# Summing V for the last two token tiles from the whole table instead of from gathered rows

## The edit

Tiles 0 to 2 gather V as before. For tiles 3 and 4 no V row is gathered. Instead each tile gets a dense weight matrix of all 16,384 experts by 128 tokens in SBUF (64 KB per partition, laid over buffers that are free by then). An expert number is split into a high part (block, 0 to 127) and a low part (row in the block). For each token, DVE makes a 128x128 matrix (pick by block) that holds the weight where the block fits, POOL one (pick by row) that holds 1 where the row fits, and PE multiplies them, which gives that token's weights by row and block. Four tokens form a batch; ACT moves a batch from PSUM with the read in order and the write strided. Tile 3's batches lie between units 262 and 317, tile 4's after the last dot product. Then the V table is loaded once, block after block, by 128 transfers of 0.52 MB, and each block is multiplied with the weights of both tiles, into `acc` and `xps`. V gathers run one to each U up to 256, then one to every second U.

```diff
+def v_before(n):
+    lag, steady = GROUP + LAG, 2 * PICKS
+    if n <= lag:
+        return 0
+    if n <= lag + steady:
+        return n - lag
+    return min(GATHERED * PICKS, steady + (n - lag - steady) // 2)
...
+BUILD_FROM, BUILD_UNITS, SUM_AT = 262, 56, 300
...
+            def second_keys(t, b):
...
+                for i in range(BATCH):
+                    at = slice(BATCH * b + i, BATCH * b + i + 1)
+                    last = nc.gpsimd.tensor_scalar(second_hot[number % 2][:, i, :], gap[:, :], low[t][:, at], None, ALU.is_equal)
+                last.then_inc(second_ok, 1)
...
+            def load_block(i):
...
+                pool.dma_start(row_slot[block_slot(i)], a["v"][KEYS * i:KEYS * i + KEYS, :]
+                               ).then_inc(row_in[block_slot(i)], 16)
...
-            for n in range(TILES * PICKS + GROUP + LAG):
-                if n < TILES * PICKS:
-                    gather_u(n)
-                if n >= GROUP + LAG:
-                    gather_v(n - GROUP - LAG)
...
+            for n in range(TILES * PICKS):
+                gather_u(n)
+                for m in range(v_before(n), v_before(n + 1)):
+                    gather_v(m)
+                for b in batches_behind(n):
+                    second_keys(3, b)
+            for b in left_batches():
+                second_keys(3, b)
+            for b in range(2):
+                second_keys(4, b)
+            for i in range(SLOTS):
+                load_block(i)
+            for b in range(2, BATCHES):
+                second_keys(4, b)
+            for i in range(SLOTS, KEYS):
+                load_block(i)
...
+            def widen(t, b):
...
+                for i in range(BATCH):
+                    last = mm(F[number % 2][:, KEYS * i:KEYS * i + KEYS], second_hot[number % 2][:, i, :],
+                              first_hot[number % 2][:, i, :], start=True, stop=True)
+                last.then_inc(mm_wide, 1)
...
+            def add_block(t, i):
...
+                for c in range(2):
+                    last = mm(sum_of[t][:, 512 * c:512 * c + 512], wide[t][:, i, :],
+                              row_slot[block_slot(i)][:, 512 * c:512 * c + 512],
+                              start=False, stop=(i == KEYS - 1), skip_group_check=True)
...
+            residual_sum(4)
+            turn_gated(4)
+            for b in range(BATCHES):
+                widen(4, b)
+                if b % 5 == 4:
+                    add_block(3, b // 5)
+            for i in range(LEAD, KEYS + LEAD):
+                if i < KEYS:
+                    add_block(3, i)
+                add_block(4, i - LEAD)
...
+            def copy_wide(t, b):
...
+                act.wait_ge(mm_wide, number + 1)
+                copy(wide[t][:, :, BATCH * b:BATCH * b + BATCH].rearrange("p i t -> p t i"),
+                     F[number % 2][:, :].rearrange("p (t i) -> p t i", t=BATCH)).then_inc(ev_wide, 1)
...
+            def first_keys(t, b):
...
+                for i in range(BATCH):
+                    at = slice(BATCH * b + i, BATCH * b + i + 1)
+                    last = v.tensor_scalar(first_hot[number % 2][:, i, :], gap[:, :], high[t][:, at], weight_t[t][:, at],
+                                           ALU.is_equal, ALU.mult)
+                last.then_inc(first_ok, 1)
```

More of the change, by code:

```diff
@@ L42 @@
 NGROUPS = TILES * PICKS // GROUP
+GATHERED = 3
+SUMMED = (3, 4)
+V_GROUPS = GATHERED * PICKS // GROUP
+DOT_GROUPS = 4
+BATCH = 4
+BATCHES = P // BATCH
+LEAD = 6
 PAIRED = (0, 2)
@@ L187, in group_at, with weighed_at @@
     return g - 1 if at == 0 and 1 <= g <= NGROUPS else None
-def finish_at(number):
-    t, at = divmod(number - V_AFTER + 1, UNITS)
-    return t - 1 if at == 0 and 1 <= t <= TILES else None
+def weighed_at(number):
+    if number == LAST_WEIGHED:
+        return V_GROUPS - 1
+    g = group_at(number, 1)
+    return None if g == V_GROUPS - 1 else g
+def v_before(n):
[5 more added lines that the diff above has]
+    return min(GATHERED * PICKS, steady + (n - lag - steady) // 2)
 def u_place(n):
-    return n if n < GROUP + LAG else 2 * n - GROUP - LAG
+    return n + v_before(n)
+V_PLACE = {v: n + 1 + v for n in range(TILES * PICKS) for v in range(v_before(n), v_before(n + 1))}
 def v_place(n):
-    return 2 * n + GROUP + LAG + 1 if n < TILES * PICKS - GROUP - LAG else n + TILES * PICKS
+    return V_PLACE[n]
+PLACES = TILES * PICKS + GATHERED * PICKS
 def row_count(place):
@@ L211, in rows_at, with finish_at, batches_at, batches_behind @@
 def rows_at(number):
-    return range(DOTS * (number - V_AFTER), DOTS * (number - V_AFTER) + DOTS) if number >= V_AFTER else ()
+    return range(v_before(DOTS * number), v_before(DOTS * number + DOTS))
+def finish_at(number):
+    rows = rows_at(number)
+    return rows[-1] // PICKS if rows and rows[-1] % PICKS == PICKS - 1 else None
+BUILD_FROM, BUILD_UNITS, SUM_AT = 262, 56, 300
+def batches_at(number):
+    at = number - BUILD_FROM
+    if not 0 <= at < BUILD_UNITS:
+        return ()
+    return range(BATCHES * at // BUILD_UNITS, BATCHES * (at + 1) // BUILD_UNITS)
+def batches_behind(n):
+    return batches_at((n - 8) // DOTS) if n % DOTS == 0 else ()
+def left_batches():
+    return range(batches_at((TILES * PICKS - 2 - 8) // DOTS)[-1] + 1 if batches_at((TILES * PICKS - 2 - 8) // DOTS)
+                 else max(b for n in range(TILES * PICKS) for b in batches_behind(n)) + 1, BATCHES)
+def block_slot(i):
+    return (PLACES + i) % SLOTS
+def idx_total(t):
+    return SHARE * PARTS * (t + 1) if t < GATHERED else SHARE * PARTS * GATHERED + t - GATHERED + 1
 def chunks(t):
@@ L263, in tables @@
                pick_row=np.repeat(np.eye(HD)[:, 0:2], P, axis=1),
-               count16=np.tile(np.arange(TOPK)[None, :], (P, 1)))
+               count16=np.tile(np.arange(TOPK)[None, :], (P, 1)),
+               key_numbers=np.tile(np.arange(KEYS)[None, :], (P, 1)))
     return {k: np.ascontiguousarray(v.astype(np.float32)) for k, v in out.items()}
@@ L360, in build @@
         slot_user = {u_place(n): ("u", n) for n in range(TILES * PICKS)}
-        slot_user.update({v_place(n): ("v", n) for n in range(TILES * PICKS)})
+        slot_user.update({v_place(n): ("v", n) for n in range(GATHERED * PICKS)})
         pj = wv(PJ, IN_COLS)
@@ L424, in build @@
         eidx_f = [wv(R + 5504 + 256 * i, 256) for i in range(PARTS)]
+        pick_f = wv(R + 5504, PICKS)
+        flat_cos, flat_sin = (ap[:, :, :].rearrange("p t c -> p (t c)")[:, 0:P] for ap in (cos64, sin64))
+        turned = {3: pair_idx[:, 1, :], 4: flat_cos.bitcast(U32)}
+        high = {3: kvw[:, 0:P], 4: flat_sin}
+        low = {3: kvw[:, P:2 * P], 4: late[:, SPARE:SPARE + P]}
+        weight_t = {3: late[:, SPARE + P:SPARE + 2 * P], 4: late[:, SPARE + 2 * P:SPARE + 3 * P]}
+        halves = [wv(PJ + P * i, P).bitcast(U32) for i in range(2)]
+        h_kept = keys_all[:, 0:D_MODEL]
+        first_hot = [three(ap, BATCH) for ap in (held64[:, :], keys_all[:, 1024:1536])]
+        second_hot = [three(keys_all[:, 1536 + 512 * i:2048 + 512 * i], BATCH) for i in range(2)]
+        y_last = {3: h_kept, 4: hbuf[:, :]}
         F = [ctx.enter_context(nc.psum_tensor(f"F{i}", [P, 512], F32)) for i in range(4)]
@@ L667, in _ @@
                 sp.wait_ge(st_stored[i], 16 * len(range(i, HEADS, ST_BUFS)))
+            sp.wait_ge(ev_ps, 4 * TILES)
+            sp.dma_start(h_kept, h_d).then_inc(xres_in, 16)
+            store_y(GATHERED - 1)
+            for t in SUMMED:
+                store_last(t)
+            sp.wait_ge(y_out, 48 * GATHERED + 64)
         @block.gpsimd
@@ L1107, in unit @@
                     spread_ln2(number // UNITS)
-                if group_at(number, 6) is not None and group_at(number, 6) >= FIRST_LEFT:
-                    weigh(group_at(number, 6))
                 for n in rows_at(number):
                     add_row(n)
+                if number == ENDS[SAMPLE] + 2:
+                    turn_gated(3)
+                if number == SUM_AT:
+                    residual_sum(3)
+                for b in batches_at(number):
+                    widen(3, b)
             def run_units(t, step):
@@ L1361, in gelu @@
                 act.wait_ge(dot_ok, GROUP * (g + 1))
-                nc.scalar.activation(dots[:, g % 2, :], dots[:, g % 2, :], ACT.Gelu).then_inc(gel_ok, 1)
+                nc.scalar.activation(dots[:, g % DOT_GROUPS, :], dots[:, g % DOT_GROUPS, :], ACT.Gelu).then_inc(gel_ok, 1)
             def fill(g):
@@ L1381, in finish @@
                 act.wait_ge(y_ok, min(t + 3, TILES))
+                if t == GATHERED - 1:
+                    act.wait_ge(picks_ok, chunk_number(SAMPLE, PART))
                 if t:
@@ L1389, in finish, with finish_last @@
                 nc.scalar.activation(stat[:, 58:60], stat[:, 56:58], ACT.Sqrt).then_inc(root_f, 1)
+            def copy_wide(t, b):
+                number = BATCHES * (t - GATHERED) + b
+                if t == 4 and b == 0:
+                    act.wait_ge(y_out, 48 * GATHERED)
```

(76 more changed lines are left out.)

143 lines of the change are left out of this document (112 added, 31 removed).

## The computation

```python
def peer_ffn(xn, w_q, sub_keys, u_tab, v_tab):
    ...
    def one_block(xb):
        ...
        expert = jnp.take_along_axis(cand_idx, best_j, axis=-1)
        g = jax.nn.softmax(best_s.astype(jnp.float32), axis=-1).astype(xb.dtype)
        u = jnp.take(u_tab, expert, axis=0)
        a = jax.nn.gelu(jnp.einsum('td,thkd->thk', xb, u), approximate=False) * g
        v = jnp.take(v_tab, expert, axis=0)
        return jnp.einsum('thk,thkd->td', a, v)
```

## Where the time went without the edit

| | before |
|---|---|
| time, median of 3 | 1956.37 us |
| profiled execution, span | 1959.1 us |
| PE busy | 1551.5 us (79%) |
| DVE busy | 1240.8 us (63%) |
| POOL busy | 1230.6 us (63%) |
| ACT busy | 271.9 us (14%) |
| DMA moved | 765.32 MB, mean 391 GB/s |
| gathers of U and V | 640 and 640 |

### Its profile

One profiled execution on the slowest core, in us unless ns is written; L12 is line 12 of the kernel. 1 busy time (PEld: TensorE's weight loads), 2 busy tenths in 40 slices (PEclk: granted clock), 3 DMA queues, 4 the chain that ended last, 5 costly groups with the idle time before them and its releaser, 6 DMA issues.

```text
span 1959.1 us, 18953 instructions
## 1 busy us (share of the span) xinstructions
PE 1551.5 (79%) x6535; PEld 620.6 (32%) x6535; DVE 1240.8 (63%) x3197; ACT 271.9 (14%) x650; POOL 1230.6 (63%) x1302
## 2 busy tenths in 40 slices
PE   7997869977789868896878767778997766666677
PEld 4573435632243622242343512124454000000010
DVE  1489876599765776367744788975458954544420
ACT  2321212101131011011211001021111000000000
POOL 0125575666777665567776676774676777677773
PEclk9999889987899989898988977887898676666679
DMA  8869999999999999999999999999899999999998
GB/s 308 290 237 396 364 409 409 386 409 391 410 409 410 409 405 410 410 377 410 409 387 409 409 409 409 402 398 392 338 409 409 409 409 409 410 410 409 409 409 320
DMA packets 219744, 765.32 MB, mean 391 GB/s; under 512 B 26592, under 2 KB 34336, under 8 KB 218624
## 3 DMA queue, kind: packets, MB, share of 16 engines
q0 software_dynamic: 186608, 686.24, 88.4%
q1 hardware_dynamic: 30640, 74.94, 10.2%
q10 hardware_dynamic: 2400, 2.92, 0.4%
HBM read 756.81 MB, written 7.19 MB: 390 GB/s over the span
## 4 chain that ended last, share of the span: by engine, by line
PE 30%; DMA 29%; DVE 21%; POOL 13%; issue 6%; ACT 2%; SPq 0%; DVEq 0%; POOLq 0%; ACTq 0%
DMA rows<-in_v,pair_idx 22%; PE acc L1088 9%; DVE rows L1822 8%; POOL rows L718 7%; POOL rows L708 6%; DMA rows<-in_u,eidx 5%; PE F L765 4%; PE F L1017 3%; PE F L979 3%; PE F L940 2%; DVE work L1701 1%; DVE work L1709 1%; PE F L895 1%; DVE work L1703 1%; DVE work L1761 1%
## 5 line engine op out<-in xcount | busy, mean ns | idle before, releaser
L1088 PE MATMUL acc<-rows,spread_w 128*32 128x512 f32 x2560 | 778.3, 742 | 305.1 <-DMA rows<-in_v,pair_idx 304.3
L1822 DVE CUSTOM_DVE_ANT_0 rows<-rows,xps 128x1024 f32<-128x1024 f32 x640 | 763.2, 1218 | 398.2 <-DMA rows<-in_u,eidx 396.0
L708 POOL DMA_INDIRECT rows<-in_u,eidx x640 | 606.7, 948 | 330.3 <-issue 159.3
L718 POOL DMA_INDIRECT rows<-in_v,pair_idx x640 | 612.6, 957 | 295.5 <-issue 155.5
L1088 PEld LDWEIGHTS acc<-rows,spread_w 128*32 128x32 f32 x2560 | 112.6, 119 | 860.7 <-DMA rows<-in_v,pair_idx 705.5
L1017 PE MATMUL F<-work,wblk 128*128 128x128 f32 x640 | 81.7, 284 | 13.5 <-DMA wblk<-in_w_q 11.4
L1017 PEld LDWEIGHTS F<-work,wblk 128*128 128x128 f32 x640 | 76.2, 197 | 30.1 <-issue 16.5
L765 PE MATMUL F<-wblk,work 128*128 128x512 f32 (+1 forms) x192 | 81.8, 574 | 2.7 <-ACT work L1216 2.7
L979 PE MATMUL F<-w_o_all,work 128*128 128x512 f32 x160 | 76.2, 625 | 4.5 <-ACT work L1325 2.5
L765 PE MATMUL F<-wblk,keys_all 128*128 128x512 f32 (+1 forms) x96 | 48.4, 589 | 15.7 <-ACT work L1216 14.2
L1017 PEld LDWEIGHTS F<-work,w_q_kept 128*128 128x128 f32 x480 | 56.9, 198 | 10.9 <-issue 10.1
(11 more groups left out here) (276 smaller groups left out, 1435.6 us busy)
## 6 DMA issues: line engine op xcount, KB each, us to landing
wblk<-in_w_in SPq DMA_DIRECT2D x40, 512.0 KB, 6.8
wblk<-in_w_q SPq DMA_DIRECT2D x40, 512.0 KB, 7.8
rows<-in_u,eidx POOLq DMA_INDIRECT x640, 11.2
rows<-in_v,pair_idx POOLq DMA_INDIRECT x640, 11.4
rows<-in_w_in POOLq DMA_DIRECT2D x4, 2048.0 KB, 12.7
rows<-in_w_q POOLq DMA_DIRECT2D x10, 512.0 KB, 13.6
w_o_all<-in_w_o SPq DMA_DIRECT2D x8, 512.0 KB, 7.6
w_q_kept<-in_w_q SPq DMA_DIRECT2D x6, 512.0 KB, 12.7
```

Of the source, the lines that this page charges most:

```text
L708: nc.gpsimd.indirect_dma_start(row_slot[u_place(n) % SLOTS], None, a["u"], bass.IndirectOffsetOnAxis(eidx[:, t % 2, pick:pick + 1], 0)).th ...
L718: nc.gpsimd.indirect_dma_start(row_slot[v_place(n) % SLOTS], None, a["v"], bass.IndirectOffsetOnAxis(pair_idx[:, t % 2, item:item + 1], 0) ...
L1088: last = mm(acc[lo:lo + ROPE, 512 * c:512 * c + 512], spread_w[:, g % 2, at:at + ROPE], row_slot[v_place(q) % SLOTS][:, 512 * c:512 * c + ...
L1822: v.tensor_tensor_reduce(row_slot[at % SLOTS], row_slot[at % SLOTS], xps[:, :], 1.0, 0.0, ALU.mult, ALU.add, dots[:, g % 2, k:k + 1]).then ...
```

## A guess before measuring

The prediction took the DMA queue to bound the gathers and PE the pass over the V table. Last dot product 1673 + batches 64 + pass 442 + ends 5 = 2184 us; it predicted 2180 us, range 2120 to 2260.

## On the chip

Run time went up by 14.9%.

The kernel after took 2252.1 us (median of 4 runs, 2249.05 to 2255.58) against 1955.82 us before (median of 4): a ratio of 1.149, interval 1.144 to 1.154, slower by 296 us. It moved 699.40 MB instead of 765.32 MB.

What follows compares the result with a forecast made beforehand.

Steps and rivals of the forecast that it cites:

- this step: Pass over the V table: four matmuls a block, eight records of 0.43 us, 3.45 us a block, 442 us, bound by PE.
- One division in it: Pass over the V table: 16 records in 7.13 us taken as 0.43 us each at about full clock.
- The first term off: End of the last dot product: 1628 us plus 35 us for POOL's comparisons and 10 us for DVE, near 1673 us.
- The mark it started from: Gathers up to the last dot product: 1956 us less 328 us for 256 dropped V gathers, 1628 us.
- The second term off: Tile 4's 32 batches after the last dot product: about 2 us each with handoffs, 64 us in all.
- the ends: Ends of the kernel, added to the sum after the pass: about 5 us.
- strongest rival: Pass keeps to transfers, 1.28 us a block, POOL's comparisons fit between gathers: 1861 us; chance of faster 3%.

## Review

### Why the prediction was right, and where its terms were off

**The main cause.** The forecast was 2180 us (its sum gave 2184), in a range of 2120 to 2260 us; measured were 2252 us, 8 us under its upper end. The change trades 256 gathers of V for a pass over the table that runs behind everything else, and that pass is bound by TensorE and not by the transfers. Each 128-row block needs four float32 matmuls of 128x512, each seen as two records of 0.43 us, 3.44 us together; its transfer of 0.52 MB needs 1.28 us at 409 GB/s. The pass took 429 us behind the batches, at full clock, with PE never idle. With one tile's two matmuls left out the kernel took 2033 us instead of 2252; with 114 of the 128 transfers left out it took 2255 us, the same. The forecast rested on this step, that the matmuls and not the transfers bound the pass, and it held: 442 us forecast for the whole pass, 429 us behind the batches and 10 us between them measured. One division in it was loose: 16 records in 7.13 us are 0.446 us each and not 0.43, which would have given 456 us for the pass and 2198 us in all. The 0.43 us that it used is what the pass then showed. By the page "FP8 and Floating Point Precision" of the Trainium skill (TensorE Precision Notes) a true float32 product takes four passes through the array; the trace agrees, as the float16 version of the pass needs 0.86 us a block, a quarter of 3.44.

**Why V rows had been cheap for TensorE.** Gathered items used 128x32 weights with the two halves side by side, 1.2 us of PE an item (454 us for 384 items in the changed kernel) and hidden under the gathers. The dense form costs 1.72 us of PE per tile and block, and nothing is left to hide it under, because tile 4's weights are complete only behind the last dot product and tile 3's shortly before it. Saved transfers (256 x 1.28 = 328 us) were a real saving, but it was taken out of a stretch where TensorE had room, and 522 us of tail were added.

**The first term off: the last dot product.** Forecast 1673 us, measured 1730. The mark it started from, 1628 us, is the old time less the 328 us of dropped gathers; it holds some 5 us of work behind the last row. To this the forecast added 35 us for GpSimd's comparisons of tile 3, at an assumed 0.3 us each taken from VectorE's 0.29 us, and 10 us for VectorE. A comparison takes GpSimd 0.606 us, and since it both compares and issues gathers, leaving out 120 of these 128 brought the last dot product some 50 us forward; all of tile 3's batches together cost 57 us. The other 45 us, for which the forecast had 10 us of VectorE, lay before the batches: from 1100 to 1500 us the queue moved 353 GB/s instead of 396 in the kernel before, 43 x 400 / 409 = 42 us. There GpSimd waited 76 us for slots that VectorE still had to read, against 25 us in the kernel before, and 39 against 49 us for TensorE's. With dot products of half width about 20 us of the 45 came back, so VectorE accounts for those; what the other 25 us are stays open. Going back to one V gather per U did not help (2278 us): the queue then starved later, with VectorE 95% busy.

**The second term off: the batches.** Forecast 64 us, measured 87. GpSimd set the pace here too: it first spent 7.4 us on issuing the 14 transfers that the free slots allow, which the forecast did not count, and then 74 us on the comparisons of the other 30 batches, 2.3 us for four, where the forecast had 1.2 and 2.0 for a whole batch. The six blocks of tile 3 between the batches, 10 us of matmuls that the forecast had put in the pass, hid under this: GpSimd waited for TensorE for no more than 3.3 us. Whether more blocks of tile 3 could have been hidden there was not tested. With one broadcast comparison on VectorE instead (0.69 us a batch) and none on GpSimd the stretch fell to about 60 us and the kernel to 2195 us.

**Together:** against the kernel before, 328 us of gathers fell away, the last dot product gave 102 us of that back, and the tail added 522 us (87 for the batches, 429 for the pass, 6 for the ends): 296 us more. Against the forecast, 57 us for the last dot product, 23 for the batches, 13 less for the pass and 1 for the ends are the 68 us between 2184 and 2252.

**The rival.** The forecast's strongest rival was that matmuls overlap or pack, so that the pass keeps to the transfers' pace (1861 us). They did not: each record came 0.43 us behind the one before. With only one of four matmuls a block it did keep to it, at 402 GB/s, and the kernel took 1972 us: even then not faster, since the last dot product still ended some 100 us after 1628 us and the batches took longer than the rival's 64 us. What made the plan pay was a change of arithmetic with two further edits. Float16 in the pass alone gave 1981 us; with the comparisons in one operation on VectorE it was 1944 us against 1960 (ratio 0.993, 0.990 to 0.995); with a copy that writes in order as well it was 1920 us (0.981, 0.978 to 0.984).

**ScalarE's copy.** The strided write cost 1.04 us against 0.585 us turned, but in float32 the GpSimd comparisons hid it. It became the limit only in float16, where it took 2.4 to 2.8 us and TensorE waited for it.

### What to carry to other kernels

Before trading gathers for a dense pass, price both engines for each block: the bytes that one pass saves are shared by all tiles, but the matmuls are paid for each tile, and they must fit under the transfer of the block (here 3.44 against 1.28 us in float32, 0.86 in float16). Ask too what can run beside the pass: work that depends on the last result of a full pipeline is a tail, and every microsecond of it counts whole. An engine that issues the gathers is no idle engine: work put on it between them can delay the queue (here 73 us of comparisons cost some 50), and its price has to be measured, not taken from another engine's.

### What the runs showed of the hardware

- A 128x128 float32 comparison with one tensor read takes GpSimd 0.606 us, VectorE 0.36 to 0.41 us with its second operation (a multiplication); four at once on VectorE by broadcasting take 0.69 us. The page "GPSIMD Engine Reference" of the Trainium skill (4.1 Engine selection) calls GpSimd roughly at line rate for elementwise work with one input; at this small shape it took about one and a half times VectorE's time, and the measurement decides.
- ScalarE's 128x512 copy out of PSUM takes 0.586 us when it writes four neighbouring elements at a time and reads with a stride, no more than the 0.586 us of a copy of that shape in the kernel before; with every written element 512 bytes apart in float32 it takes 1.04 us, and 256 bytes apart in float16 2.44 to 2.8 us. The page "SBUF — State Buffer" of the Trainium skill (Door 1) tells of 16-byte lines that make steps to a new line dear; the trace agrees for the write in direction, and the lines alone do not explain why float16 costs more than float32.
- A block transfer that turns float32 into float16 on the way took as long as a plain one. In the fastest version the pass moved 204 GB/s of float16, which is 0.262 MB every 1.28 us, the time of 0.524 MB at 409 GB/s: it went as if the bytes read set the pace.
- TensorE's granted clock was 1.00 through 429 us of unbroken matmuls, and 0.56 from 1500 to 1730 us, where PE was busy 94 of 230 us.
